# Strassen's scheme for u as well as z in the gating layers of an eight-core decoder trunk, with a new order on the engines

**Trace summary.** One profiled execution on the slowest core, in us unless ns is written; L12 is line 12 of the kernel. 1 busy time (PEld: TensorE's weight loads), 2 busy tenths in 40 slices (PEclk: granted clock), 3 DMA queues, 4 the chain that ended last, 5 costly groups with the idle time before them and its releaser, 6 DMA issues.

```text
span 1920.0 us, 30563 instructions; the slowest of 8 cores (1917.4 to 1920.0 us)
## 1 busy us (share of the span) xinstructions
PE 1889.7 (98%) x9260; PEld 884.0 (46%) x9260; DVE 1512.9 (79%) x2197; ACT 759.7 (40%) x1410; POOL 78.7 (4%) x152
## 2 busy tenths in 40 slices
PE   8999999999999999999999999999999999999997
PEld 4444444444444444444444444444444444444446
DVE  4398767876999878998767876588679997799975
ACT  5633254323444315444254322642144442444432
POOL 0000000000000000000000000000000000000000
PEclk9999999999999999999999999999999999999999
DMA  8743543444444434444543354333444444445572
GB/s 179 176 83 72 94 75 65 76 96 81 89 88 88 89 66 88 88 88 88 99 75 61 75 89 87 66 67 72 83 79 87 87 88 80 88 85 109 110 138 88
DMA packets 38778, 171.97 MB, mean 90 GB/s; under 512 B 2912, under 2 KB 19424, under 8 KB 20448
## 3 DMA queue, kind: packets, MB, share of 16 engines
q0 software_dynamic: 21312, 151.00, 43.5%
q1 hardware_dynamic: 17312, 19.03, 3.2%
HBM read 312.63 MB, written 8.39 MB: 167 GB/s over the span
## 4 chain that ended last, share of the span: by engine, by line
PE 92%; DVE 2%; ACT 2%; issue 2%; DMA 1%; DVEq 0%; ACTq 0%; POOLq 0%
PE bank L597 40%; PE bank L666 18%; PE bank L546 11%; PE bank L540 10%; PE bank L481 4%; PE bank L397 3%; PE bank L659 3%; PE bank L698 2%; PE bank L554 1%; ACT conv L743 1%; DVE tm L1078 1%; DMA wslot<-wt 1%; ACT y_sb L746 0%; DVE bank L1074 0%; PE bank L691 0%
## 5 line engine op out<-in xcount | busy, mean ns | idle before, releaser
L597 PE MATMUL bank<-side 128*128 128x512 bf16 x1536 | 374.0, 379 | 1.0 <-ACT bank L889 1.0
L666 PE MATMUL bank<-y_sb,wslot 128*128 128x512 bf16 x1376 | 298.6, 379 | 0.0
L597 PE MATMUL bank<-hT,wslot 128*128 128x512 bf16 x1024 | 262.8, 379 | 0.0
L546 PE MATMUL bank<-hT,wslot 128*128 128x512 bf16 x1024 | 241.9, 379 | 0.1
L597 PEld LDWEIGHTS bank<-side 128*128 128x128 bf16 x1536 | 149.2, 98 | 183.7 <-issue 6.0
L666 PEld LDWEIGHTS bank<-y_sb,wslot 128*128 128x128 bf16 x1376 | 134.6, 98 | 162.4
L737 ACT ACTIVATE sq<-x_sb 128x512 f32<-128x512 f32 (+1 forms) x126 | 77.7, 616 | 298.9 <-DVE x_sb L1245 273.2
L911 ACT ACTIVATE gx<-bank 128x512 f32<-128x512 f32 x128 | 76.6, 599 | 291.4 <-PE bank L597 291.4
L1016 DVE TENSOR_TENSOR acc<-acc,sq 128x512 fp32r<-128x512 f32 (+1 forms) x126 | 85.1, 676 | 94.3 <-ACT sq L737 94.3
L597 PEld LDWEIGHTS bank<-hT,wslot 128*128 128x128 bf16 x1024 | 99.9, 98 | 120.9 <-issue 1.0
L546 PEld LDWEIGHTS bank<-hT,wslot 128*128 128x128 bf16 x1024 | 97.2, 98 | 106.7 <-issue 1.9
(11 more groups left out here) (134 smaller groups left out, 2642.6 us busy)
## 6 DMA issues: line engine op xcount, KB each, us to landing
wslot<-wt POOLq DMA_DIRECT2D x133, 1024.0 KB, 9.0
x_sb<-x SPq DMA_DIRECT2D x8, 1024.0 KB, 16.6
gx<-wt POOLq DMA_DIRECT2D x6, 1024.0 KB, 10.0
out<-x_sb SPq DMA_DIRECT2D x9, 512.0 KB, 12.4
wslot<-wt POOLq DMA_DIRECT2D x8, 512.0 KB, 9.8
out<-x_sb SPq DMA_DIRECT2D x14, 256.0 KB, 2.3
wsb_sb<-wsb SPq DMA_DIRECT2D x2, 1024.0 KB, 8.8
side<-wt POOLq DMA_DIRECT2D x1, 1024.0 KB, 18.4
```

Of the source, the lines that this page charges most:

```text
L546: i = e.matmul(banks[b][:, :], lhsT=W[:, jj, 0, k, :], rhs=hT[:, k, tb * TB:(tb + 1) * TB], start=(k == 0), stop=(k == KD - 1))
L597: i = e.matmul(banks[b][:, :], lhsT=left[:, u, k, :], rhs=right[:, k, :], start=(fresh and k == 0), stop=(k == 3), skip_group_check=True)
L666: i = e.matmul(banks[b][:, :], lhsT=W[:, dd, c, :], rhs=y_sb[:, c, tb * TB:(tb + 1) * TB], start=(c == 0), stop=(c == KI - 1))
```

**Timings so far.**

| what | value |
|---|---|
| time, median of 3 runs | 1921.9 us |
| the profiled execution: its own time / its span | 1921.73 us / 1920.0 us |
| TensorE busy | 1889.7 us (98%) |
| VectorE busy | 1512.9 us (79%) |
| ScalarE busy | 759.7 us (40%) |
| TensorE's share of the chain that ended last | 92% |
| granted clock of TensorE, over the 8 cores | 0.997 to 0.998 |

**Task.**

```python
def mixer_a(h, w_in, v_norm_g, w_s, b_s, w_out):
    u, v, z = jnp.split(h @ w_in, 3, axis=-1)            # each (b, s, D_INNER)
    v = rmsnorm(v, v_norm_g)
    vc = v.reshape(b, s // CHUNK, CHUNK, A_GROUPS, D_INNER // A_GROUPS)
    ws = jnp.where(causal[None], w_s, 0)                 # (G, T, S), lower triangle
    mixed = jnp.einsum("gts,bnsgc->bntgc", ws, vc)
    mixed = mixed + jnp.transpose(b_s)[None, None, :, :, None]
    y = u * mixed.reshape(b, s, D_INNER) * jax.nn.silu(z)
    return y @ w_out

def reference(x, ...):
    for i in range(DEPTH):
        h = rmsnorm(x, norm_g[i])
        x = x + (mixer_a if i % 2 == 0 else mixer_b)(h, ...)
    return rmsnorm(x, final_g)
```

**Patch.** It touches the gating stages 1, 4 and 5 above all. There, u is computed by Strassen's scheme together with z: the letter u in the product helpers is now 0 for z and 1 for u, and the weight sums cover both (`uzsum`). The m sums move into the two banks of the fifth products (`BE`), in a new order. The row-scaled mixing matrices (`make_wb`) of groups 1 to 7 are made by ScalarE in 8 pieces; VectorE still makes that of group 0. The two roots for the next stage's norm move from groups 1 and 2 to the end of group 7. In the v part, VectorE adds the second 22 output ahead of the copies (`copy_22` is split off `output_22`), and ScalarE computes the row scale of v behind the first seed of group 0. Stage 0 keeps its u sums; its roots and row scale move in the same way.

```diff
+M_ORDER = ((0, 0), (1, 1), (1, 0), (0, 1))
+Y_ORDER = ((0, 0), (1, 1), (0, 1), (1, 0))
...
-                for g in range(8):
+                for g in range(8 if s else 0):
+                    self.weight_sums(s, "uz", g)
+                    self.load((s, "uz", g))
+                    for u in range(2):
+                        for part, bank in (("a1", BA), ("a2", BA), ("b1", BB), ("b2", BB), ("b3", BB), ("c", BC)):
+                            self.take((s, part, "zu"[u], g), bank[u])
+                    for i, name in enumerate((("e", "z", g), ("e", "u", g)) + tuple(("m", 2 * g + jj, tb) for jj, tb in M_ORDER)):
+                        self.take((s,) + name, BE[i % 2])
...
+                            S = uzsum[g % 2]
+
+                            def product(part, u, left, right, fresh):
+                                b, _ = N.psum[s, part, "zu"[u], g]
+                                for k in range(4):
+                                    i = e.matmul(banks[b][:, :], lhsT=left[:, 1 - u, k, :], rhs=right[:, k, :], start=(fresh and k == 0), stop=(k == 3), skip_group_check=True)
+                                i.then_inc(full[b], 1)
+
+                            def m1(u):
+                                bank_for((s, "a1", "zu"[u], g))
+                                product("a1", u, W[:, 0, :, 0:4], hq[0][0], True)
+
+                            def m5(u):
+                                bank_for((s, "e", "zu"[u], g))
+                                e.wait_ge(wsum_vec, N.wsum[s, "uz", g, 1])
+                                product("e", u, S[:, 1], hsum[0], True)
+
+                            def m6(u):
+                                wait_emptied((s, "a1", "zu"[u], g))
+                                e.wait_ge(wsum_vec, N.wsum[s, "uz", g, 2])
+                                product("b1", u, S[:, 2], hsum[1], False)
...
+                            def m7(u):
+                                wait_emptied((s, "b1", "zu"[u], g))
+                                e.wait_ge(wsum_vec, N.wsum[s, "uz", g, 0])
+                                product("b2", u, S[:, 0], hsum[2], False)
...
+                            m1(0)
+                            m1(1)
+                            m5(0)
+                            m2(0)
+                            m6(0)
+                            m5(1)
+                            m6(1)
+                            e.wait_ge(wb_done, wb_count(s, g))
+                            if g == 0:
+                                wait_emptied((s, "b3", "v", 1, 3))
+                            m_group(0, 0)
+                            m_group(1, 1)
+                            m7(0)
+                            m7(1)
+                            m3(0)
+                            m2(1)
+                            m4(0)
+                            m_group(1, 0)
+                            m3(1)
+                            m4(1)
+                            for t in range(NTB if g == 7 else 0):
+                                make_root((s, "root", t), s - 1, o * T + t * TB, TB)
+                            m_group(0, 1)
+                            continue
+                        Z11, Z12, Z21, Z22 = (W[:, jj, 1, 4 * kh:4 * kh + 4, :] for jj in range(2) for kh in range(2))
...
+                        for t in range(NTB if g == 7 else 0):
+                            make_root((s, "root", t), s, o * T + t * TB, TB)
                         m_group(1, 1)
...
+                    def row_scale():
+                        e.wait_ge(ssvs_done, a_count(s) + 1)
+                        e.activation(out=rstdv[:, :], in_=ssvs[:, :], func=AF.Ln, scale=1.0 / DI, bias=eps_t[:, 0:1]).then_inc(vln_done, 1)
+                        e.wait_ge(vln_done, a_count(s) + 1)
+                        e.activation(out=rstdv[:, :], in_=rstdv[:, :], func=AF.Exp, scale=-0.5).then_inc(vroot_done, 1)
...
+                    def make_wb(g):
+                        for tc in range(NTC):
+                            i = e.activation(out=wsTs[g % 2][:, tc, :], in_=wsb[:, g * 128:(g + 1) * 128], func=AF.Copy, scale=rstdv[:, tc:tc + 1])
+                        i.then_inc(wb_done, 1)
+
+                    for g in range(8 if s else 0):
+                        def seed(u):
+                            a = wait_full((s, "a1", "zu"[u], g))
+                            b, n = N.psum[s, "b1", "zu"[u], g]
+                            e.wait_ge(emptied[b], n - 1)
+                            e.activation(out=banks[b][:, :], in_=banks[a][:, :], func=AF.Copy).then_inc(emptied[a], 1)
+
+                        def fifth(u):
+                            b = wait_full((s, "e", "zu"[u], g))
+                            e.activation(out=tm[u][:, :], in_=banks[b][:, :], func=AF.Copy).then_inc(emptied[b], 1)
+
+                        seed(0)
+                        if g == 0:
+                            row_scale()
+                        fifth(0)
+                        seed(1)
+                        b = wait_full((s, "a2", "z", g))
+                        silu_for(2 * g, 0, banks[b][:, :]).then_inc(emptied[b], 1)
+                        if g:
+                            e.wait_ge(gated22_done, uz_count(s, g) - 9)
+                        fifth(1)
+                        wait_emptied((s, "b2", "z", g))
+                        silu_for(2 * g + 1, 1, tm[0][:, :]).then_inc(silu22_done, 1)
+                        b = wait_full((s, "c", "z", g))
+                        silu_for(2 * g, 1, banks[b][:, :]).then_inc(emptied[b], 1)
+                        b = wait_full((s, "b3", "z", g))
+                        silu_for(2 * g + 1, 0, banks[b][:, :]).then_inc(emptied[b], 1)
+                        if g < 7:
+                            make_wb(g + 1)
+                    for t in range(NTB if s else 0):
+                        make_root((s, "root", t), o * T + t * TB, TB)
+                    for g in range(0 if s else 8):
...
+            def uz_weight_sum(sx, g, i):
+                slot, m, _ = N.tile[sx, "uz", g]
+                W, S = uz_tile(sx, g), uzsum[g % 2]
...
+                    wait_full((sx, ("e", "e", "b1", "b1")[i], "v", 1, 3))
+                if i == 0:
+                    e.wait_ge(w_in[slot][0], m)
+                    e.tensor_tensor(out=S[:, 0], in0=A11, in1=A21, op=ALU.subtract).then_inc(wsum_vec, 1)
+                elif i == 1:
+                    e.tensor_tensor(out=S[:, 1], in0=A21, in1=A22, op=ALU.add).then_inc(wsum_vec, 1)
+                elif i == 2:
+                    e.wait_ge(wsum_vec, N.wsum[sx, "uz", g, 1])
+                    e.tensor_tensor(out=S[:, 2], in0=S[:, 1], in1=A11, op=ALU.subtract).then_inc(wsum_vec, 1)
+                else:
+                    e.wait_ge(wsum_vec, N.wsum[sx, "uz", g, 2])
+                    e.tensor_tensor(out=S[:, 3], in0=A12, in1=S[:, 2], op=ALU.subtract).then_inc(wsum_vec, 1)
...
                             if ahead:
                                 v_weight_sum(s, 1, 0)
-                            elif t0 == 2:
-                                z_weight_sums(s, 0)
-                            seed_c(t0 + 1)
+                            elif last:
+                                uz_weight_sum(s, 0, 0)
+                                uz_weight_sum(s, 0, 1)
+                            seed_c(t1)
                             output_22(t0)
+                            copy_22(t0)
                             if ahead:
                                 v_weight_sum(s, 1, 1)
+                            elif last:
+                                uz_weight_sum(s, 0, 2)
+                                uz_weight_sum(s, 0, 3)
+                            output_22(t1)
+                            copy_22(t1)
                             copy_squared("c", n0, t0 + 4, t0)
-                            output_22(t0 + 1)
                             if ahead:
                                 v_weight_sum(s, 1, 2)
                             copy_squared("b3", n1, t0, t0)
-                            copy_squared("c", n0, t0 + 5, t0 + 1)
+                            copy_squared("c", n0, t1 + 4, t1)
+                            copy_squared("b3", n1, t1, t1)
                             if ahead:
                                 v_weight_sum(s, 1, 3)
-                            copy_squared("b3", n1, t0 + 1, t0 + 1)
                     e.wait_ge(ssv_done, N.ssv[s, 3, NTC - 1] if s == 0 else N.ssv[s, 3, 3])
                     e.tensor_reduce(out=ssvs[:, :], in_=ssv[:, :].rearrange("p (a c) -> p a c", c=4), axis=AX.X, op=ALU.add).then_inc(ssvs_done, 1)
                     e.wait_ge(vroot_done, a_count(s) + 1)
                     e.wait_ge(masked, la + 1)
                     make_wb(s, 0)
-                    for g in range(8):
+                    for g in range(8 if s else 0):
...
+                        def gated(part, jj, tb):
+                            b = wait_full((s, part, "u", g))
```

(146 more changed lines are left out.)

39 lines of the change are left out of this document (15 added, 24 removed).

**After the run.** Faster: a run takes 1.6% less time than it did.

The changed kernel takes 1890.7 us against 1921.57 us for the kernel before on the same chip: a ratio of 0.9838 with a 95% interval of 0.9824 to 0.9853, 1.6% faster. Ratios here, and the times told of the experiments, leave out executions in which one die ran at a lower granted clock. The profiled execution took 1890.32 us and its span is 1888.7 us, 31.3 us under the span of before.

What follows compares the result with a forecast made beforehand. The prediction took TensorE to bound the groups of stages 1, 4 and 5. It summed 1921.9 - 20.7 (products) - 7 (v) + 4 (first groups) to about 1898 us, with a range of 1889 to 1912 us.

Steps and rivals of the forecast that it cites:

- The product term: Groups of stages 1, 4 and 5: one four-matmul product fewer on TensorE in each, 24 x 0.86 = 20.7 us saved.
- VectorE as the possible limit: Each group: VectorE's work sums to 12.2 us, some 0.7 us under TensorE's 12.98 us, so TensorE stays the limit.
- The rival story of the prediction: VectorE's bank waits don't fit beside its 12.2 us; groups stretch to 15 us, 1950 us; slower by over 2% given 0.04.
- The first groups: Group 0 of each stage: row scale between the first and fifth product's copies costs about 4 us together.
- v: In v, second 22 sum moves ahead of a copy; TensorE's 7.6 us idle should mostly go, 7 us saved.
- The terms beside the products: In v, 7 us saved; in group 0 of the stages together, 4 us lost.

**Why the prediction was right, and which of its terms were off.**

The main cause of the gain is the one that the prediction named: one product of four matmuls less in each of 24 groups, with TensorE as the limit of the group. With the new orders around the groups alone, and u still in sums of eight matmuls, the kernel took 1910.55 us; the rest of the change, u by Strassen's scheme with what goes with it in the group, took the other 19.9 us to 1890.7. And with one product done twice in each of these groups of the changed kernel, so that TensorE had its old count of matmuls, the profiled execution took 1910.99 us, a group going from 13.03 to 13.89 us, where it was 13.84 us before the change.

- **The product term** was set at 20.7 us; it came to 19.7 us. In stage 4 it was 5.64 us and not 6.9. There ScalarE has a table load more to do in the first group, and TensorE waits 0.96 us for its copy of u's fifth product; another 0.35 us are lost in the seventh group, where a seed of VectorE comes late, and the cause of that is open.
- **VectorE as the possible limit.** The prediction had counted 12.2 us of VectorE's work to 12.98 us of TensorE's. The trace after shows 12.24 us of work, by the distance of starts, in groups of 13.03 us, with both idle places ended by TensorE. How near the limit was, the changed kernel with the row-scaled matrices back on VectorE shows: VectorE ran without a gap, groups grew to 13.37 us, and 6.2 us were lost. The rival story of the prediction (waits for banks that don't fit, 1950 us) didn't happen.
- **The first groups: the term with the wrong sign.** The prediction charged 4 us for the row scale of v, which now stands between ScalarE's first copies of group 0, behind the first seed (the copy of a half-result into the bank where TensorE adds the next product). In fact the new order gave time: with the orders around the groups alone, the three group phases were 4.2 us shorter than before. In the kernel before, the row scale stood ahead of the first seed, and TensorE waited for that seed in each stage, a wait that was in the trace and that the prediction left out of its sum. Timeline of TensorE before, stages 1, 4 and 5, and of ScalarE in stage 4:

```profile
304.76 1.02 PE L540 MATMUL bank<-side 128*128 128x512 bf16 x4 [0.36 <-ACT bank L862]
1024.31 1.02 PE L540 MATMUL bank<-side 128*128 128x512 bf16 x4 [1.64 <-ACT bank L862]
1244.58 1.02 PE L540 MATMUL bank<-side 128*128 128x512 bf16 x4 [1.64 <-ACT bank L862]
```

```profile
1021.65 1.28 ACT L839 ACT_TABLE_LOAD   x1 [1.00 <-DVE ssvs L1108]
1022.95 0.30 ACT L839 ACTIVATE rstdv<-ssvs,eps_t 128x8 f32<-128x8 f32 x1
1023.34 0.21 ACT L841 ACTIVATE rstdv<-rstdv 128x8 f32<-128x8 f32 x1
1023.48 0.58 ACT L862 ACTIVATE bank<-bank 128x512 f32<-128x512 f32 x1
```

  These are 3.6 us, and with 0.17 us more for each, by which a product outlasts the distance to the next start, 4.1 of the 4.2 us. With the row scale put back ahead of the seed in the changed kernel, 2.1 us were lost and not 4: in stage 5 the wait was 0.50 us and not 1.64, since the roots, moved to the end of stage 4, save the table load there, and in stage 4 the wait took the place of the 0.96 us for u's fifth product.
- **v** was set at 7 us and gave 8.5 us, 8.2 of it with the orders around the groups alone. The 7.6 us of TensorE's idle time for the second 22 sum (the addition on VectorE that finishes a block and frees its bank), in 12 waits, cost 9.6 us with the overlap of 0.17 us each. Some 1.2 us went to new waits at the start of v in stages 1 and 5, where v takes 48.9 us and not the 48.3 us of stage 4; they have the cause of the next point.
- **Left out: the start of the convolution stages, 2.7 us lost.** The output products of the gating stages now begin at bank 4 and not 0, so the last of their 16 sums is in bank 3, where the first fifth product of the next stage wants to begin. The changed kernel shows it at the start of stage 2: the last addition out of the output bank, on VectorE, and then TensorE.

```profile
458.06 0.68 DVE L1466 TENSOR_TENSOR x_sb<-bank,x_sb 128x512 f32<-128x512 f32 x1
```

```profile
456.39 1.03 PE L681 MATMUL bank<-hT,wslot 128*128 128x512 bf16 x4
459.02 1.02 PE L681 MATMUL bank<-side 128*128 128x512 bf16 x4 [1.61 <-DVE x_sb L1466]
```

Some 4 us into each of these stages TensorE waited 0.24 us for ScalarE in the kernel before, and that wait is gone. The loss of 1.3 us in each of two stages is there with the orders around the groups alone as well; that it is the first bank alone, and what the outputs would pay at bank 0, was not tried.

Sum by these terms: 19.7 + 4.2 + 8.5 + 1.0 (stage 0) + 0.6 (input, scatter) - 2.7 = 31.3 us, against 23.7 forecast. The terms beside the products were valued at 3 us in all and came to 11.6, with 0.6 of scatter. So the main mechanism was right, and for the rest the range was only just wide enough: the time lay 1.7 us above its lower end.

**What to carry to other kernels.**

Count each engine's work in one steady group by the distance of starts, not by durations: what the change takes off the first engine pays in full until the second engine's sum reaches the first's, and here the sums were 12.24 to 13.03 us. When an algorithm trades matmuls for additions, look for an operation that the adding engine can give away in the same edit; here one of 1.13 us a group decided over some 6 us. Then look at the list of what the limiting engine waits for, and put every wait that the new order touches into the sum with its sign, at the seams between stages too.

**What the runs showed of the hardware.**

**A table load of ScalarE costs what the stage has no room for.** `ACT_TABLE_LOAD` stands in ScalarE's stream where it goes over from Silu to Ln and Exp, or back. In the kernel before, the row scale stood ahead of the first seed. In stage 1 no load was needed for it, since the last root of stage 0 had left Ln and Exp in place, and TensorE waited 0.36 us for the seed; in stages 4 and 5 a load of 1.28 us stood ahead of Ln, and TensorE waited 1.64 us. The difference is the load's 1.28 us, in full. The same difference comes back in the changed kernel with the row scale put ahead of the seed: 0.50 us in stage 5 without a load, 1.78 us in stage 4 with one.

In the changed kernel itself, the roots at the end of stage 4 save the load of stage 5, whereas stage 4 comes after a convolution stage that used Silu. Timeline of ScalarE in stage 4 and in stage 5:

```profile
1006.57 0.58 ACT L945 ACTIVATE bank<-bank 128x512 f32<-128x512 f32 x1 [0.18 <-PE bank L568]
1007.37 1.28 ACT L924 ACT_TABLE_LOAD   x1 [0.22 <-DVE ssvs L1258]
1008.66 0.30 ACT L924 ACTIVATE rstdv<-ssvs,eps_t 128x8 f32<-128x8 f32 x1
...
1216.81 0.58 ACT L945 ACTIVATE bank<-bank 128x512 f32<-128x512 f32 x1 [0.18 <-PE bank L568]
1217.62 0.30 ACT L924 ACTIVATE rstdv<-ssvs,eps_t 128x8 f32<-128x8 f32 x1 [0.23 <-DVE ssvs L1258]
1218.01 0.21 ACT L926 ACTIVATE rstdv<-rstdv 128x8 f32<-128x8 f32 x1
...
1218.97 0.59 ACT L945 ACTIVATE bank<-bank 128x512 f32<-128x512 f32 x1
1219.58 1.28 ACT L933 ACT_TABLE_LOAD   x1
1220.87 0.60 ACT L933 ACTIVATE gx<-bank 128x512 f32<-128x512 f32 x1
```

And TensorE in the first group of stage 4, from its first product to the next group's:

```profile
1005.39 1.89 PE L568 MATMUL bank<-hT,wslot 128*128 128x512 bf16 x8
...
1012.78 0.38 PE L559 MATMUL bank<-gx,y_sb 128*128 128x128 bf16 x4 [0.96 <-ACT tm L949]
...
1019.50 1.89 PE L568 MATMUL bank<-hT,wslot 128*128 128x512 bf16 x8
```

The first group of stage 4 lasts 14.11 us and that of stage 5 13.19 us (1215.63 to 1228.82), so here the load costs 0.92 of its 1.28 us. The whole group phases are 1.27 us apart (106.13 and 104.86 us); the other 0.35 us lie in the seventh group of stage 4, far behind the load, and their cause is open. With the row-scaled matrices back on VectorE, where that group shows no such wait, the two stages are 0.91 us apart (107.96 and 107.05 us). Ln starts as soon as the load ends, and the load that brings Silu back in stage 5 starts 0.02 us after the copy ahead of it. The Trainium skill, "ScalarE: Activation LUTs", section "What ACT_TABLE_LOAD costs", gives the same 1283 ns for the load, but adds some 1380 ns of drain for each switch; no such gap stands here on either side of the load, and the measurement decides.

**Small pieces on ScalarE.** The eight row-scaled pieces of 128x128 take ScalarE 2.43 us in the changed kernel, 0.30 us each, twice VectorE's 1.13 us for the same work in one operation; ScalarE had the time. The Trainium skill, in the same page and section, puts an activation with one pointer operand at 280 ns + 0.833 ns for each element, less 93 ns of overlap back to back, which makes an estimate of 294 ns for 128 elements; the trace agrees within 4%, with 2.43 us for eight.
